# A mixture of experts on one core: a fixed first block for each expert, weights and rows split into high and low parts, router and dispatch in one stage

## The chip, the cores and the metric

The kernel runs on one core of one Trainium2 chip. The metric is the device time of one execution in microseconds (us). Lower is better. The kernel before took 3185.82 us (median of 3 runs, 3181.49 to 3186.29).

## The reference: what is computed

The program is two transformer blocks on 512 tokens (T) of width 1024 (D). The change touches the last part of the first block, a mixture of 16 experts in 4 groups of 4. Each token goes to the best group, and there to its two best experts:

```python
probs = softmax(ht @ w_router); sel = probs + b_router
group_score = top_k(sel.reshape(N, 4, 4), 2)[0].sum(-1); g_idx = argmax(group_score)
_, e_idx = top_k(where(in_group, sel, -inf), 2)         # two experts of the chosen group
gate_w = probs[e_idx] / probs[e_idx].sum()
...
def expert_block(args):
    xb, e = args
    return (silu(xb @ w1[e]) * (xb @ w3[e])) @ w2[e]
ys = lax.map(expert_block, (xs, blk_expert)).reshape(P, D) * slot_w[:, None]
out = segment_sum(ys, slot_tok)
```

w1 (gate) and w3 (up) are 1024 x 512 for each expert, w2 (down) 512 x 1024, all float32: 2 MB each, 6 MB an expert, 96 MB for all 16. The 512 tokens make 1024 entries, 64 an expert in the mean. Around it stand layer norms (`norm_mix`, `norm_ffn_in` ahead, `norm_ffn` behind).

## The kernel before, in words

The program is a row of stages. A stage (`k.stage`) is one block of instructions for each of the five engines, PE (TensorE), DVE (VectorE), ACT (ScalarE), POOL (GpSimd) and SP (SyncE), and the engines meet at its end. Within a stage each engine runs its own instructions in the order written, and waits on semaphores. A DMA is issued by an engine's queue and runs by itself; SP's queue takes the DMAs in the order written, so that a DMA whose wait is not met holds up all those written behind it.

The stages that matter are, in order:

- `norm_ffn_in` (`norm_stage`, L479 and following): a layer norm of x by channel tiles, with sums by PE. Its last step is ACT's `activation(dst[:, c, :], ...)` at L542, eight tiles, which writes `h`.
- `router_stage` (L2056): loads the router's weights, multiplies h with them (64 recorded products at L2080), and finds the two experts of every token by comparing entries pair by pair on DVE (68 small steps, one waiting for the other).
- `dispatch_stage` (L2137): PE counts the entries of each expert and turns h into rows (32 transposes, L2204), ACT copies them (L2211), SP stores them in DRAM (`h_rows`); DVE works out the place of every entry in blocks of 128 rows (`slots`), and the list of the blocks' experts (`plan`); POOL then writes token numbers to these places in DRAM (`slot_token`, eight scatters at L2184).
- `experts_stage` (L2270): a loop over blocks of 128 rows, as many as the plan says; with the drawn inputs there are 17. For one block SP loads its list of tokens (`load_index`) and the expert's three weight matrices, whole, into the three strips of `k.w` (2 MB each, L2305, L2307, L2311); POOL gathers the rows of h (`xg`, L2320); PE turns them (`turn_rows`, L2330), does the gate and up products in plain float32 (L2341), turns the next block's rows, turns the hidden rows (L2346), and does the down product (L2354). ACT computes the sigmoid and copies, DVE multiplies and copies. Each strip of `k.w` is loaded anew when PE is done with it (`gate_done`, `up_done`, `down_done`). ACT stores the result to `y_rows` (L2379).
- `combine_stage` (L2405): POOL gathers the two result rows of every token (L2420), DVE weighs them (L2428), PE turns them back.

Elsewhere in the program products are made differently: a float32 weight tile W is split into a high part (ACT copies it to a shortened float type, `fp32r`) and a low part (DVE subtracts the high part from W), and the product is three products of such parts. The norms, the attention's and the second block's products (`tail` stage: L2948 ACT splits, L3044 DVE splits, L2887 PE multiplies) are examples.

## Time and profile before

| | |
|---|---|
| median of 3 runs | 3185.82 us |
| the profiled execution, its own time | 3187.43 us |
| its span, first to last instruction | 3185.7 us |
| mean granted TensorE clock, of full speed | 0.906 |
| PE busy | 2728.6 us (86%) |
| DVE busy | 1517.8 us (48%) |
| ACT busy | 946.5 us (30%) |
| read from and written to DRAM | 361.11 and 27.80 MB |

The span is cut by stages. The layer norm ahead of the router ends near 1282 us, the first expert product starts at 1363.29 us, the last block's rows are stored at 1761.44 us, and the second block starts behind that. So some 80 us go to the router and the dispatch, and some 398 us to 17 blocks. Busy time is an average over very different stages. Engines' records show when they ran and what ended the wait before; "issue" in the last column means that nothing that the profile shows was waited for.

### The profile page before, as it was taken

Reading aid. Unit: us, or ns where it says so; the run is one execution under the profiler, and the core shown is the slowest. Engines: PE = TensorE matmul, PEld = TensorE weight load, DVE = VectorE, ACT = ScalarE, POOL = GpSimd, SP = SyncE. Lnnn points to the kernel's source line nnn. Section 1 sums busy time; section 2 is a strip of 40 time slices with the busy share of each in tenths; the row PEclk is TensorE's granted clock in tenths of the full one; section 3 lists DMA queues with packets and bytes.
Section 4 is the critical chain, followed back from the end, with each engine's and each line's share of the span. In section 5 each row is a group of like instructions: output and inputs, shape, how many; then the busy total and the mean of one; then the engine's idle time right before and its main releaser. Section 6 shows DMA issues by size and latency. Waiting matters only on the chain. (4 is left out here: it accounts for less than half of the span.)

```text
span 3185.7 us, 32864 instructions
## 1 busy us (share of the span) xinstructions
PE 2728.6 (86%) x12575; PEld 1996.8 (63%) x12575; DVE 1517.8 (48%) x2296; ACT 946.5 (30%) x1497; POOL 61.4 (2%) x161
## 2 busy tenths in 40 slices
PE   7999799678887899389999478899999666899998
PEld 6777687556665775344444234578887665778886
DVE  6778435545656574311111444463344885453334
ACT  4333222224434322111111223353232323353233
POOL 0000000000000000100000100000000000000000
PEclk8999699889887999599999788899999887999999
DMA  7667343211210740088888201123232112222330
GB/s 241 212 218 240 130 155 143 86 53 47 53 34 27 272 151 1 31 325 309 324 304 301 83 26 43 57 71 101 93 101 71 16 30 80 80 79 93 93 106 27
DMA packets 304736, 390.75 MB, mean 123 GB/s; under 512 B 23560, under 2 KB 211451, under 8 KB 304348
## 3 DMA queue, kind: packets, MB, share of 16 engines
q1 hardware_dynamic: 295196, 354.33, 33.7%
q0 software_dynamic: 6960, 25.70, 2.1%
q10 hardware_dynamic: 2448, 8.91, 0.7%
q8 instruction: 89, 1.46, 0.2%
q14 instruction: 43, 0.35, 0.0%
HBM read 361.11 MB, written 27.80 MB: 122 GB/s over the span
## 5 line engine op out<-in xcount | busy, mean ns | idle before, releaser
L2887 PE MATMUL banks<-big,tail_w_parts 128*128 128x512 f32 x1920 | 442.9, 393 | 16.9 <-DVE tail_w_parts L3044 16.9
L2887 PEld LDWEIGHTS banks<-big,tail_w_parts 128*128 128x128 f32 x1920 | 363.3, 189 | 95.0 <-DVE tail_w_parts L3044 17.5
L2887 PE MATMUL banks<-h_parts_second,tail_w_parts 128*128 128x512 f32 x1440 | 333.1, 392 | 12.8 <-DVE h_parts_second L3069 12.8
L1264 PE MATMUL banks<-h_parts,ssm_w_parts 128*128 128x512 f32 x984 | 267.1, 433 | 61.6 <-DVE ys_plain L1535 26.6
L2887 PEld LDWEIGHTS banks<-h_parts_second,tail_w_parts 128*128 128x128 f32 x1440 | 272.5, 189 | 71.2 <-issue 14.4
L3044 DVE TENSOR_TENSOR tail_w_parts<-w_second,tail_w_parts 128x2048 fp32r<-128x2048 f32 x70 | 160.3, 2292 | 283.2 <-ACT tail_w_parts L2948 283.2
L1264 PEld LDWEIGHTS banks<-h_parts,ssm_w_parts 128*128 128x128 f32 x984 | 205.2, 212 | 119.8 <-DVE ssm_w_parts L1514 42.5
L2341 PE MATMUL banks<-w,experts_xt 128*128 128x512 f32 x544 | 238.9, 597 | 0.9 <-DVE experts_xt L2388 0.9
L2948 ACT ACTIVATE tail_w_parts<-w_second 128x2048 fp32r<-128x2048 f32 x70 | 133.8, 1914 | 265.4 <-PE banks L2887 265.3
L2341 PEld LDWEIGHTS banks<-w,experts_xt 128*128 128x128 f32 x544 | 104.2, 192 | 132.6 <-issue 132.6
L601 PE MATMUL banks<-h_parts,ssm_parts 128*128 128x512 f32 x576 | 135.8, 398 | 14.8 <-DVE ssm_parts L590 11.6
L894 PE MATMUL banks<-h_parts,qkv_parts 128*128 128x512 f32 x552 | 145.5, 416 | 3.4 <-SPq L154 3.4
L601 PE MATMUL banks<-h_parts,front_parts 128*128 128x512 f32 x576 | 134.5, 395 | 8.5 <-DVE front_parts L590 6.4
L601 PEld LDWEIGHTS banks<-h_parts,ssm_parts 128*128 128x128 f32 x576 | 110.8, 193 | 39.9 <-DVE ssm_parts L590 12.4
L2354 PE MATMUL banks<-w,experts_ht 128*128 128x512 f32 x272 | 121.3, 599 | 13.1 <-ACT experts_ht L2374 13.1
L601 PEld LDWEIGHTS banks<-h_parts,front_parts 128*128 128x128 f32 x576 | 109.6, 191 | 32.7 <-DVE front_parts L590 6.5
L894 PEld LDWEIGHTS banks<-h_parts,qkv_parts 128*128 128x128 f32 x552 | 106.0, 198 | 36.9 <-issue 11.4
L1099 DVE SCALAR_TENSOR_TENSOR attention_mod_sum<-w,silu_c,attention_mod_sum 128x512 f32<-128x512 f32 x168 | 126.2, 751 | 5.1
L1514 DVE TENSOR_TENSOR ssm_w_parts<-w,ssm_w_parts 128x1024 fp32r<-128x1024 f32 x41 | 50.0, 1225 | 157.4 <-ACT ssm_w_parts L1391 157.4
L3078 DVE TENSOR_TENSOR tail_q<-tail_r 128x512 f32<-128x512 f32 x64 | 41.4, 689 | 160.7 <-ACT tail_r L2971 160.7
L2394 DVE TENSOR_TENSOR experts_t<-banks,experts_sig 128x512 f32<-128x512 f32 x17 | 11.8, 692 | 202.4 <-ACT experts_sig L2370 202.4
L2971 ACT ACTIVATE tail_r<-banks,cols 128x512 f32<-128x512 f32 x64 | 40.5, 685 | 205.9 <-PE banks L2887 205.9
(606 smaller groups left out, 3812.7 us busy)
## 6 DMA issues: line engine op xcount, KB each, us to landing
w_second<-in_mlp_w_dram SPq DMA_DIRECT2D x64, 1024.0 KB, 5.1
w<-in_w_exp_gate_dram SPq DMA_DIRECT2D x17, 2048.0 KB, 8.9
w<-in_w_exp_up_dram SPq DMA_DIRECT2D x17, 2048.0 KB, 8.8
w<-in_w_exp_down_dram SPq DMA_DIRECT2D x17, 2048.0 KB, 10.8
w<-in_w_in_dram SPq DMA_DIRECT2D x65, 512.0 KB, 3.9
w<-in_mod_mix_w_dram SPq DMA_DIRECT2D x24, 1024.0 KB, 5.0
w<-in_mod_ffn_w_dram SPq DMA_DIRECT2D x24, 1024.0 KB, 5.0
w<-in_w_in_dram SPq DMA_DIRECT2D x16, 1024.0 KB, 6.9
```

The source lines that it names most:

```text
L601: mm = pe.matmul(out, self.parts[:, n % 2, w, kk, f * P:(f + 1) * P], x[:, v, kk, :], start=(start and kk == 0 and j == 0), stop=(stop and ...
L894: mm = pe.matmul(ps[:, bank, :], parts[:, j, w, kk, :], k.hp[:, x, kk, :], start=(kk == 0 and n == 0), stop=(kk == KD - 1 and n == 2))
L1099: ins = dve.scalar_tensor_tensor(out=acc, in0=w, scalar=by, in1=acc, op0=ALU.mult, op1=ALU.add)
L1264: mm = pe.matmul(ps[:, t % 2, :], parts[:, t % SPLITS, w, kk, :], k.hp[:, x, kk, :], start=(kk == 0 and j == 0), stop=(kk == KD - 1 and j ...
L1514: dve.tensor_tensor(parts[:, t % SPLITS, 1], raw[:, t % RAWS], parts[:, t % SPLITS, 0].bitcast(F32), ALU.subtract).then_inc(s["w_low"], 1)
L2341: mm = pe.matmul(ps[:, 2 + slot, :], xt[:, kk, :], strip(k, slot)[:, kk, :], start=(kk == 0), stop=(kk == KD - 1))
L2354: mm = pe.matmul(ps[:, 5 + half, :], ht[:, f, :], strip(k, 2, KE)[:, f, half * STRIP:(half + 1) * STRIP], start=(f == 0), stop=(f == KE - 1))
L2887: mm = pe.matmul(ps[:, bank(n, f), :], w_part(n, w)[:, kk, f * P:(f + 1) * P], x[:, v, kk, :], start=(first_chunk(n) and kk == 0 and j == ...
L2948: act.activation(w_part(n, 0), raw_half(k, n), ACT.Copy).then_inc(s["high_done"], 1)
L2971: act.activation(r[:, c % 2, :], ps[:, bank(n, c % HT), :], ACT.Relu, bias=k.cols[:, b1 + at:b1 + at + 1]).then_inc(s["relu_done"], 1)
L3044: dve.tensor_tensor(w_part(n, 1), raw_half(k, n), w_part(n, 0).bitcast(F32), ALU.subtract).then_inc(s["low_done"], 1)
L3078: dve.tensor_tensor(q[:, c % 2, :], r[:, c % 2, :], r[:, c % 2, :], ALU.mult).then_inc(s["squared"], 1)
```

## The change

- **First blocks.** Every expert now has one fixed block of 128 places (its first 128 entries), written out in the program in a loop that is unrolled: `for n in range(NE)`. Entries beyond 128 go to spill blocks, which run behind in a loop as before, with plain float32 products. The places lie in DRAM as `rows[p, n]`, row p of block n.
- **Split.** Each weight matrix is loaded in two halves of 1 MB (`EH = 6` halves an expert: 0 and 1 gate, 2 and 3 up, 4 and 5 down). `high` (ACT) and `low` (DVE) split each half into `expert_parts`; the rows (`high_x`, `low_x`) and the hidden values (`high_hidden`, `low_hidden`) are split as well. The products are three of parts each. There is one set of raw halves (`k.w`) and one set of parts: a half is loaded anew when its `low` is done, and split anew when PE has used its parts.
- **Down product a block behind.** PE runs `down(n - 1)` behind the gate and up products of block n. ACT and DVE split the gate and up halves of expert n+1 ahead of the down halves of expert n, and SP's DMAs stand in an order of their own.
- **Router and dispatch in one stage.** The logits are computed at the end of `norm_ffn_in`, the router's weights and the first expert's halves are loaded in `norm_mix`. Ranks are found with whole comparisons of 4 x 4 entries. Rows of h are scattered by POOL straight to their places in DRAM (eight scatters of 128 rows), and a block's rows are loaded by a plain DMA.

```diff
-NBLK = NE + (TOP * T - NE) // P
+SPILL = (TOP * T - NE) // P
+NBLK = NE + SPILL + 1
...
+            if experts and not logits:
+                experts.load_router(sp)
+                for h in range(EH):
+                    experts.load(sp, 0, h)
...
+            if logits:
+                pe.wait_ge(experts.router_loaded, 32)
+                for c in range(KD):
+                    pe.wait_ge(s["out_done"], c + 1)
+                    pe.matmul(ps[0:NE, 2, :], experts.wr[:, c, :], dst[:, c, :], start=(c == 0), stop=(c == KD - 1))
...
+        order = [(0, h) for h in range(4)]
+        for n in range(NE):
+            order += [(n + 1, h) for h in range(4) if n + 1 < NE] + [(n, h) for h in (4, 5)]
+        self.done = {at: i + 1 for i, at in enumerate(order)}
...
+    def load(self, sp, n, h):
+        if n:
+            sp.wait_ge(self.low_done, self.done[n - 1, h])
+        w = self.k.ins[("w_exp_gate", "w_exp_up", "w_exp_down")[h // 2]][0][n]
+        src = w[h % 2 * KE * P:(h % 2 + 1) * KE * P, :] if h < 4 else w[:, h % 2 * STRIP:(h % 2 + 1) * STRIP]
+        sp.dma_start(self.raw(h).rearrange("p (k n) -> p k n", k=KE), src.rearrange("(k p) n -> p k n", p=P)).then_inc(self.raw_loaded[h], 16)
...
+    def load_x(self, sp, n):
+        sp.dma_start(self.xg[:, n % 2, :], self.rows[:, n, :]).then_inc(self.x_loaded[n % 2], 16)
...
+    def high(self, act, n, h):
+        act.wait_ge(self.raw_loaded[h], 16 * (n + 1))
+        if n and h < 4:
+            act.wait_ge(self.up_used, 4 * (n - 1) + h + 1)
+        elif n:
+            act.wait_ge(self.down_used, 2 * (n - 1) + h - 3)
+        act.activation(self.high_part(h), self.raw(h), ACT.Copy).then_inc(self.high_done, 1)
+
+    def low(self, dve, n, h):
+        dve.wait_ge(self.high_done, self.done[n, h])
+        dve.tensor_tensor(self.low_part(h), self.raw(h), self.high_part(h).bitcast(F32), ALU.subtract).then_inc(self.low_done, 1)
+
+    def products(self, pe, n, h, out, x, first, start, stop):
+
+        pe.wait_ge(self.low_done, self.done[n, h])
+        for kk in range(KE):
+            for j, (v, w) in enumerate(((0, 0), (0, 1), (1, 0))):
+                mm = pe.matmul(out, x[:, v, first + kk, :], self.tile(h, w, kk), start=(start and kk == 0 and j == 0),
+                               stop=(stop and kk == KE - 1 and j == 2))
+        mm.then_inc(self.up_used if h < 4 else self.down_used, 1)
...
+            sp.wait_ge(m.scattered, 16 * 2 * TB)
+            m.load_x(sp, 0)
+            for h in range(2):
+                m.load(sp, 1, h)
+            m.load_x(sp, 1)
+            for h in range(2, 4):
+                m.load(sp, 1, h)
...
-            for j in range(2):
-                for b in range(TB):
-                    pool.indirect_dma_start(m.slot_token, bass.IndirectOffsetOnAxis(ap=m.slots[j][:, b:b + 1], axis=0),
-                                            tokens[:, b:b + 1], None).then_inc(m.tokens_stored, 16)
-            pool.wait_ge(m.tokens_stored, 16 * 2 * TB)
+            for b in range(TB):
+                pool.wait_ge(s["h_copied"], 2 * b + 2)
+                for j in range(2):
+                    pool.indirect_dma_start(k.rows, bass.IndirectOffsetOnAxis(ap=m.slots[j][:, b:b + 1], axis=0),
+                                            ht[:, b, :], None).then_inc(m.scattered, 16)
+            pool.wait_ge(m.scattered, 16 * 2 * TB)
...
+            for n in range(NE):
+                if 1 <= n and n + 1 < NE:
+                    for h in range(4):
+                        m.load(sp, n + 1, h)
+                if n + 2 < NE:
+                    sp.wait_ge(s["x_turned"], n + 1)
+                    m.load_x(sp, n + 2)
+                if n + 1 < NE:
+                    for h in (4, 5):
+                        m.load(sp, n + 1, h)
...
+            def down(n):
+                pe.wait_ge(s["hidden_low"], n + 1)
+                if n:
+                    pe.wait_ge(s["y_copied"], 2 * n)
+                for half in range(2):
+                    m.products(pe, n, 4 + half, ps[:, 5 + half, :], ht, 0, True, True)
...
+            turn(0)
+            for n in range(NE):
+                pe.wait_ge(s["x_low"], n + 1)
+                for slot in range(2):
+                    for h in range(2):
+                        m.products(pe, n, 2 * slot + h, ps[:, 2 + slot, :], xt, h * KE, h == 0, h == 1)
+                if n + 1 < NE:
+                    turn(n + 1)
+                if n:
+                    down(n - 1)
+                pe.wait_ge(s["hidden_done"], n + 1)
                 for f in range(KE):
                     mm = pe.transpose(ps[:, 4, f * P:(f + 1) * P], hidden[:, f * P:(f + 1) * P], k.ident[:])
                 mm.then_inc(s["hidden_turned"], 1)
+            down(NE - 1)
...
+            high_x(0)
+            for n in range(NE):
+                if n:
+                    high_hidden(n - 1)
+                if n + 1 < NE:
+                    m.high(act, n + 1, 0)
+                    m.high(act, n + 1, 1)
+                act.wait_ge(m.up_used, 4 * n + 2)
+                act.activation(sig[:], ps[:, 2, :], ACT.Sigmoid).then_inc(s["sig_done"], 1)
+                if n + 1 < NE:
+                    m.high(act, n + 1, 2)
+                    m.high(act, n + 1, 3)
+                    high_x(n + 1)
+                for half in range(2):
+                    m.high(act, n, 4 + half)
+                    if n:
+                        copy_y(n - 1, half)
+                if n:
+                    store_y(n - 1)
+            high_hidden(NE - 1)
+            copy_y(NE - 1, 0)
+            copy_y(NE - 1, 1)
+            store_y(NE - 1)
...
+            low_x(0)
+            for n in range(NE):
+                if n:
+                    low_hidden(n - 1)
+                if n + 1 < NE:
+                    m.low(dve, n + 1, 0)
+                    m.low(dve, n + 1, 1)
                 dve.wait_ge(s["sig_done"], n + 1)
                 dve.tensor_tensor(t[:], ps[:, 2, :], sig[:], ALU.mult).then_inc(s["gated"], 1)
+                if n + 1 < NE:
+                    m.low(dve, n + 1, 2)
                 dve.wait_ge(s["gated"], n + 1)
+                dve.wait_ge(m.up_used, 4 * n + 4)
+                dve.tensor_tensor(hidden[:], t[:], ps[:, 3, :], ALU.mult).then_inc(s["hidden_done"], 1)
+                if n + 1 < NE:
+                    m.low(dve, n + 1, 3)
+                    low_x(n + 1)
+                for half in range(2):
+                    m.low(dve, n, 4 + half)
+            low_hidden(NE - 1)
```

Two engines show what moves. On SP, in the experts' stage, `w<-in_w_exp_...` are weight loads (their DRAM tensors by name), `experts_index<-slot_token` the load of a token list, `expert_x<-expert_rows` that of a block's rows; ISA rows set registers or semaphores. Before, one round of the loop reads:

```order
L2305 ISA
L2305 DMA w<-in_w_exp_gate_dram 128x8x512
L2307 DMA w<-in_w_exp_up_dram 128x8x512
L2298 ISA
L2298 DMA experts_index<-slot_token 128x1
L2310 ISA
L2311 DMA w<-in_w_exp_down_dram 128x4x1024
```

After, from the end of the routing stage into the experts' stage (a row with x2 is the two halves of a matrix), SP has:

```order
L2115 DMA expert_x<-expert_rows 128x1024
L2112 DMA w<-in_w_exp_gate_dram 128x4x512 x2
L2115 DMA expert_x<-expert_rows 128x1024
L2112 DMA w<-in_w_exp_up_dram 128x4x512 x2
L146 UNCONDITIONAL_BRANCH
L2326 UNCONDITIONAL_BRANCH
L153 ISA x10
L2115 DMA expert_x<-expert_rows 128x1024
L2112 DMA w<-in_w_exp_down_dram 128x4x512 x2
L2112 DMA w<-in_w_exp_gate_dram 128x4x512 x2
L2112 DMA w<-in_w_exp_up_dram 128x4x512 x2
```

The last four rows are the pattern of every further round: the down halves of expert n+1 now stand ahead of the gate and up halves of expert n+2, and the rows of a block behind those. On DVE, before, one round of the loop reads:

```order
L2394 TENSOR_TENSOR experts_t<-banks,experts_sig 128x512
L2396 REGISTER_ALU
L2398 TENSOR_TENSOR experts_hidden<-experts_t,banks 128x512
L2386 REGISTER_ALU
L2388 COPY experts_xt<-banks 128x512
L2400 ISA
L2401 ISA
L2402 COPY experts_y<-banks 128x512
```

After, one round of DVE reads so; the 128x2048 rows are `low`, first of the gate halves (x2), then of the up halves (one and one), and behind `expert_xt` those of the down halves (x2) of the expert before:

```order
L2127 TENSOR_TENSOR expert_parts<-w,expert_parts 128x2048 x2
L2513 TENSOR_TENSOR experts_t<-banks,experts_sig 128x512
L2127 TENSOR_TENSOR expert_parts<-w,expert_parts 128x2048
L2518 TENSOR_TENSOR experts_hidden<-experts_t,banks 128x512
L2127 TENSOR_TENSOR expert_parts<-w,expert_parts 128x2048
L2497 TENSOR_TENSOR expert_xt<-banks,expert_xt 128x1024
L2127 TENSOR_TENSOR expert_parts<-w,expert_parts 128x2048 x2
L2502 TENSOR_TENSOR expert_ht<-banks,expert_ht 128x512
```

DVE gains six subtractions of 128x2048 for each expert, and the two of the down halves stand last in the round, ahead of the hidden rows' low part of the next. On PE, the 24 float32 products of a block (16 at L2341, 8 at L2354) become 72 products of parts, and the down products moved ahead of the hidden rows' transposes.

## Rows read from the trace of the kernel before

**Rows 1.** Page, part 1: busy time and share of the span by engine.
```profile
PE 2728.6 (86%) x12575; PEld 1996.8 (63%) x12575; DVE 1517.8 (48%) x2296; ACT 946.5 (30%) x1497; POOL 61.4 (2%) x161
```

**Rows 2.** Timeline of one expert block: start, length, engine, line, operation, [idle before].
```profile
1402.80 1.04 PE L2330 MATMUL banks<-ident,experts_xg 128*128 128x128 f32 x8
...
1403.75 0.66 PE L2346 MATMUL banks<-ident,experts_hidden 128*128 128x128 f32 x4
...
1404.52 0.60 ACT L2374 ACTIVATE experts_ht<-banks 128x512 f32<-128x512 f32 x1
...
1405.17 7.13 PE L2354 MATMUL banks<-w,experts_ht 128*128 128x512 f32 x16 [0.77 <-ACT experts_ht L2374]
...
1412.14 13.90 PE L2341 MATMUL banks<-w,experts_xt 128*128 128x512 f32 x32
...
1412.44 0.69 DVE L2402 COPY experts_y<-banks 128x512 f32<-128x512 f32 x1 [7.87 <-PE banks L2354]
```

**Rows 3.** Page, part 5: groups of instructions, busy us, mean ns of one, idle.
```profile
L2887 PE MATMUL banks<-big,tail_w_parts 128*128 128x512 f32 x1920 | 442.9, 393 | 16.9 <-DVE tail_w_parts L3044 16.9
...
L3044 DVE TENSOR_TENSOR tail_w_parts<-w_second,tail_w_parts 128x2048 fp32r<-128x2048 f32 x70 | 160.3, 2292 | 283.2 <-ACT tail_w_parts L2948 283.2
...
L2341 PE MATMUL banks<-w,experts_xt 128*128 128x512 f32 x544 | 238.9, 597 | 0.9 <-DVE experts_xt L2388 0.9
...
L2948 ACT ACTIVATE tail_w_parts<-w_second 128x2048 fp32r<-128x2048 f32 x70 | 133.8, 1914 | 265.4 <-PE banks L2887 265.3
```

**Rows 4.** Windows: busy us of PE, PEld, DVE, ACT, POOL, then PEclk, DMA share, GB/s.
```profile
1188.00:1191.00 3.00, 0.64 (x4) 0.56 (x3) 0.48 (x1) 1.32 (x4) 0.49 (x2) 0.50 0.00 0
1191.00:1194.00 3.00, 2.64 (x6) 2.15 (x7) 3.00 (x6) 3.00 (x7) 0.00 (x0) 0.50 0.02 5
1194.00:1197.00 3.00, 3.00 (x13) 2.40 (x12) 2.46 (x4) 1.94 (x2) 0.00 (x0) 0.92 0.00 0
1419.00:1420.00 1.00, 1.00 (x4) 0.51 (x3) 0.00 (x0) 0.00 (x0) 0.00 (x0) 1.00 1.03 422
```

**Rows 5.** DMA issues, 1000 to 1900 us: count, KB each, median us to landing.
```profile
merge_ssm_ada_ring<-in_w_ada_dram SPq DMA_DIRECT2D x16, 1024.0 KB, 5.1
...
h_rows<-dispatch_ht SPq DMA_DIRECT2D x4, 512.0 KB, 2.6
```

**Rows 6.** Timeline from the last norm to the first expert product.
```profile
1276.39 5.75 ACT L542 ACTIVATE h<-norm_ffn_in_xc,mod 128x512 f32<-128x512 f32 x8 [0.76 <-DVE norm_ffn_in_xc L518]
...
1286.14 13.84 PE L2080 MATMUL banks<-router_wr,h 128*128 128x16 f32 x64 [11.89 <-DMA router_br<-in_b_router_dram]
...
1300.34 0.23 DVE L2100 TENSOR_TENSOR router_sel<-banks,router_red 128x64 f32<-128x64 f32 x1
...
1322.71 6.07 PE L2204 MATMUL banks<-ident,h 128*128 128x128 f32 x32
...
1328.97 0.53 DVE L2246 TENSOR_TENSOR dispatch_passed<-dispatch_end,dispatch_block_no 1x368 f32<-1x368 f32 x1
...
1330.93 1.13 POOL L2184 DMA_INDIRECT slot_token<-dispatch_tokens,slots  x1 [14.28 <-DVE plan L2251]
...
1339.98 0.96 POOL L2184 DMA_INDIRECT slot_token<-dispatch_tokens,slots  x1 [0.30 <-issue]
...
1349.71 0.34 SPq L2298 DMA_DIRECT2D experts_index<-slot_token  x1
...
1360.45 1.97 PE L2330 MATMUL banks<-ident,experts_xg 128*128 128x128 f32 x8 [31.67 <-DMA experts_xg<-h_rows,experts_index]
...
1363.29 1.22 PE L2341 MATMUL banks<-w,experts_xt 128*128 128x512 f32 x1 [0.87 <-DVE experts_xt L2388]
```

**Rows 7.** Timeline of the combining stage: last store, last gather, its rows' first use.
```profile
1761.44 0.34 ACTq L2379 DMA_DIRECT2D y_rows<-experts_y  x1
...
1777.54 0.94 POOL L2420 DMA_INDIRECT combine_rows<-y_rows,slots  x1 [0.30 <-issue]
...
1782.98 0.75 DVE L2428 TENSOR_SCALAR combine_rows<-combine_rows,weights 128x1024 f32<-128x1024 f32 x1 [0.79 <-DMA combine_rows<-y_rows,slots]
```

More of the change, by code:

```diff
@@ L2058, in router_stage, with routing_stage @@
+def routing_stage(k, m):
     ps = k.ps
     GR = NE // EG
-    with k.stage("router", "loaded", "logits_done", "vec_step", "exp_done") as (block, s, sb):
-        wr = sb("wr", [P, KD, NE])
-        br = sb("br", [P, NE])
-        probs, sel = sb("probs", [P, TB, NE]), sb("sel", [P, TB, NE])
-        rank, cmp = chosen, sb("cmp", [P, TB, NE])
-        top = sb("top", [P, TB, NE])
-        score, grank, gcmp = sb("score", [P, TB, GR]), sb("grank", [P, TB, GR]), sb("gcmp", [P, TB, GR])
-        red = sb("red", [P, TB])
+    BIG = float(2 * NBLK * P)
+    with k.stage("routing", "consts_ready", "logits_copied", "logits_turned", "exp_done", "vec_step", "chosen_ready", "pos_done", "h_turned", "h_copied",
+                 "slots_ready") as (block, s, sb):
+        lt = sb("logits", [NE, T])
+        chosen, share = sb("chosen", [P, TB, NE]), sb("share", [P, TB, NE])
+        probs, sel, top = sb("probs", [P, TB, NE]), sb("sel", [P, TB, NE]), sb("top", [P, TB, NE])
+        above, even = sb("above", [P, TB * GR, EG, EG]), sb("even", [P, TB * GR, EG, EG])
+        score, grank = sb("score", [P, TB, GR]), sb("grank", [P, TB, GR])
+        red = sb("red", [P, TB])
+        earlier, later = sb("earlier", [P, P]), sb("later", [P, EG, EG])
+        number, back = sb("number", [P, NE]), sb("back", [P, NE])
+        spill_no = sb("spill_no", [1, SPILL])
+        ones = sb("one_each", [P, NE])
+        cnt, over, end, late = (sb(n, [P, NE]) for n in ("cnt", "over", "end", "late"))
+        passed_by, pos, q, slot, low, cmp = (sb(n, [P, TB, NE]) for n in ("passed_by", "pos", "q", "slot", "low", "cmp"))
+        g = [sb(f"g{j}", [P, TB]) for j in range(2)]
+        passed = sb("passed", [1, SPILL, NE])
+        plan_f = sb("plan_f", [1, SPILL + 1])
+        ht = m.plain[:, 8:10].rearrange("p h n -> p (h n)").rearrange("p (b d) -> p b d", b=TB)
@@ L2192, in _ @@
             for b in range(TB):
[L2193 to L2199 removed]
+                mm = pe.transpose(ps[:, 1, b * NE:(b + 1) * NE], lt[:, b * P:(b + 1) * P], k.ident[0:NE, 0:NE])
@@ new lines, in _ @@
+            step(dve.tensor_tensor(sel[:], probs[:], every(m.br), ALU.add))
+            dve.wait_ge(s["consts_ready"], 8)
+            rank_entries(step, dve, grouped(chosen), above[:], even[:], grouped(sel), later[:])
+            step(dve.tensor_scalar(chosen[:], chosen[:], float(TOP), None, ALU.is_lt))
+            step(dve.tensor_tensor(top[:], sel[:], chosen[:], ALU.mult))
+            step(dve.tensor_reduce(score[:], top[:].rearrange("p b (g n) -> p b g n", n=EG), AX.X, ALU.add))
+            rank_entries(step, dve, grank[:], above[:, 0:TB], even[:, 0:TB], score[:], later[:])
@@ L2221, in _ @@
+            step(dve.reciprocal(red[:], red[:]))
+            step(dve.tensor_tensor(share[:], share[:], over_all(red[:]), ALU.mult))
+            step(dve.memset(passed_by[:, 0, :], 0.0))
             dve.wait_ge(s["pos_done"], 1)
-            step(dve.tensor_copy(cnt[:], ps[:, 1, 0:NE]))
-            step(dve.tensor_scalar(used[:], cnt[:], 0.0, None, ALU.is_gt))
+            total = ps[:, 7, 0:TB * NE].rearrange("p (b n) -> p b n", b=TB)
+            for b in range(TB):
+                step(dve.tensor_tensor(passed_by[:, b + 1, :] if b + 1 < TB else cnt[:], passed_by[:, b, :], total[:, b, :], ALU.add))
@@ new lines, in _ @@
+            step(dve.tensor_tensor_scan(end[:], ones[:], over[:], 0.0, ALU.mult, ALU.add))
+            step(dve.tensor_tensor(late[:], end[:], over[:], ALU.subtract))
+            step(dve.tensor_tensor(late[:], late[:], back[:], ALU.add))
+            step(dve.scalar_tensor_tensor(out=slot[:], in0=pos[:], scalar=float(NBLK), in1=every(number), op0=ALU.mult, op1=ALU.add))
+            step(dve.scalar_tensor_tensor(out=slot[:], in0=q[:], scalar=float(1 - P * NBLK), in1=slot[:], op0=ALU.mult, op1=ALU.add))
@@ L2271, in experts_stage @@
+            step(dve.tensor_reduce(plan_f[:, 0:SPILL], passed[:], AX.X, ALU.add))
+            step(dve.tensor_scalar(plan_f[:, 0:SPILL], plan_f[:, 0:SPILL], float(NE - 1), None, ALU.min))
+            step(dve.tensor_copy(plan_f[:, SPILL:], end[0:1, NE - 1:NE]))
+            step(dve.tensor_copy(m.plan[:], plan_f[:]))
+            for h in range(4):
+                m.low(dve, 0, h)
 def experts_stage(k, m):
@@ L2408, in combine_stage @@
     with k.stage("combine", "weighed", "turned", "scaled", "vec_step", "added") as (block, s, sb):
-        rows = [sb(f"rows{j}", [P, TB, D]) for j in range(2)]
+        rows = [m.plain[:, 2 * j:2 * j + 2].rearrange("p h n -> p (h n)").rearrange("p (b d) -> p b d", b=TB) for j in range(2)]
         t = sb("t", [P, 2, T])
```

441 lines of the change are left out of this document (214 added, 227 removed).

## The prediction

> **What bounds the kernel now.** I read the page's busy times first [rows 1]: PE is busy for 86% of the span, the other engines for half or less. That average says nothing of a stage, so I went on to the timeline of the stages that the change touches. In the experts' loop [rows 2] the reader is to see PE's records standing one behind the other: gate and up products 13.90 us, the next rows' transposes, the hidden rows' transposes, the down product 7.13 us, with one pause of 0.77 us. These pieces add up to some 23 us, and 17 rounds in the 398.2 us from 1363.29 [rows 6] to 1761.44 [rows 7] are 23.4 each, the slow first one included. PE is the bound there, and the loads are hidden. Ahead of it [rows 6] the reader is to see the opposite: from 1282.14 (the end of ACT's last norm step, 1276.39 + 5.75) to 1363.29 PE hardly works; small DVE steps, POOL's scatters and two trips through DRAM follow one another. That is 81 us.
>
> **The front part.** The logits are now eight float32 products of 512 columns behind the norm's tiles. Such a product is two records of 13.90 / 32 = 0.434 us [rows 2], so 0.87 us: from 1277.2 they end at 1284.1. At half clock they would end at 1291; the clock is what the trace doesn't fix here, and I take the full one and keep 7 us as the late end. A stage's change, ACT's copy and four transposes bring DVE's first step to 1287. The 68 router steps become 21, most of them of the 0.23 us size (0.25 with its gap); the four comparisons of 256 entries and their sum are bounded by 0.23 (64 elements) and 0.53 (368) [rows 6], I take 0.42. With ACT's exponential that is 6.3 us, to 1293.3. PE's 32 transposes (6.07 us) lie beside them; the two counting products then wait for both, to 1294.7. Some 25 steps lead to the places: 6.1 us, 1300.8. POOL's eight scatters start at 1301.1 and are spaced (1339.98 - 1330.93) / 7 = 1.29 us, the last at 1310.2. A scatter of whole rows is not in the trace. Gathered rows of the same size are used 5.4 us behind their issue [rows 7]; the token scatter's follower comes 9.7 us behind (1349.71 - 1339.98). I take 5.4, which moves the same bytes, and keep 4.3 us as the late end: 1315.6. The first block's rows (512 KB) land between 2.6 and 5.1 us later [rows 5], I take 3.9. Transposes 1.97, then high and low part of 1024 columns, about half of 1.91 and of 2.29 [rows 3] with gaps: first product at about 1324.5 instead of 1363.29. **Gain 39 us**, between 27 and 42.
>
> What costs nothing here: the weights of the first expert are loaded in the norm stages, in which SP has nothing else to do; their four subtractions on DVE (9.2 us) lie beside the scatters. The zeroing of the rows grows from 23 to 24 blocks, early in the program beside PE's products; were it not hidden, a 24th of it would show, below 2 us.
>
> **The loop, by engine.** A product of parts is 442.9 / 1920 = 0.23 us [rows 3], so 72 of them are 16.6 us against 24 x 0.87 = 20.8: PE would need 18.3 us a block with the transposes instead of 23.1, and there are 16 blocks. But DVE gets six subtractions of 2.29 [rows 3], 13.8 us, and with rows and hidden values 17.1; ACT six copies of 1.91, 11.5, and with the rest 15. A block moves 6.29 MB of weights and 1.05 MB of rows; at the 422 GB/s of [rows 4] that is 17.4 us. By any one of them a round would take 18 to 19.5.
>
> **The loop, by its longest chain.** They don't overlap, and the order on SP says why. The raw halves exist once. Gate and up halves of expert n+1 are free after their `low` early in DVE's round n, but SP first waits for the down halves of expert n, whose `low` is last in that round. So all six loads leave in one burst when DVE's round ends, and DVE's next round starts with a gate half that is third in it. Let 0 be the end of the first down half's `low`:
>
> - SP issues load 4; alone, 1 MB lands 5.1 us behind its issue [rows 5], of which 2.5 are its bytes at 422 GB/s. Load 5 is issued at 2.3 and lands at 7.6, the first gate half at 10.1, the next ones at 12.6, 15.1, 17.6. The result rows of the block before are stored about then, 0.52 MB, 1.2 us at that rate, partly ahead of the burst: 10.1 to 11.3, I take 10.9.
> - ACT's high part: 1.91, to 12.8.
> - DVE from there is the bound, as its pieces (2.29) and the two products (0.69 each [rows 2]) are slower than the loads come: low, low, product, low, product, low, rows' low part (1.2), and the first down half's low: 5 x 2.29 + 2 x 0.69 + 1.2 = 14.0; gaps and one short wait for ACT 0.7. End 27.5.
>
> **A round is 27.5 us**; without the store and the gaps it is 10.1 + 1.9 + 14.0 = 26.0, with all of the store and 1 us of gaps 28.3. PE, with 18 us of work, stands idle for some 9 us of each round; it isn't late anywhere, since its products start at -2.3 and its down product ends near 14, long before the parts are written anew.
>
> Skill and trace differ on one term. A microsecond of [rows 4] shows 422 GB/s from DRAM. The Trainium skill, SBUF — State Buffer (A bandwidth-pool intuition that's wrong), gives about 358 GB/s between HBM and a core. By that figure, as an estimate, 1 MB would take 2.9 us and a round 28.8, which over 14 rounds would add 18 us to my sum.
>
> **Ends of the loop.** From the first product to the end of the first down half's low of round 0: the products (10.3 us, and 3 for the slow clock after idling), the wait for expert 1's halves, which are loaded only behind the scatters, then ACT's last high, DVE's low, rows, low: 23.8 us. Then 14 rounds: 385. From there to the last store: products of expert 15 to 8.0, down product of expert 14 to 13.1, the last down halves split to 17.4, down product 15 to 23.3, copies and the store until ACT goes on at 27. The inputs give one expert over 128 entries (172; the next has 126), which is why 17 blocks ran: one spill block, in plain float32 with nothing beside it. Its rows and weights are loaded by then; copies 1.2, gate and up 13.9, and from there to the copied result as before, 1402.80 to 1413.13 [rows 2], 10.3: 52.8 in all. Sum 23.8 + 385 + 52.8 = 461.6 against 398.2: **loss 63 us**. Behind the last store nothing changes.
>
> **Sum.** -39 + 63 = +24 on the profiled execution's 3187.4 us (span 3185.7): 3212. That execution is 1.6 us above the median of the runs, so **3210 us**; with the ends of front and round (14 x -1.5, 14 x +0.8, -3, +11), 3187 to 3233.
>
> **Rivals.**
> 1. *The loads don't wait for each other's place* (ends faster). If gate and up halves came as soon as their buffers are free, DVE or the transfers would set the round, about 19.5 with gaps: 3210 - 14 x 8 = 3098. It decides as soon as a gate half lands before DVE's round is over. For it: every engine's sum is below 20 us, and the SP queue is the only obstacle. Against it: the order of SP's rows after the change and the order in which `low` counts, both fixed in the program.
> 2. *The chain holds, but is shorter*: latency of a load in a full queue less than 5.1, a round of 25: 3175. For it: 5.1 was measured for loads that start on an idle queue. Against it: bytes and DVE's 14 us alone are 23.4.
> 3. *PE falls back to half clock.* In [rows 4] PE idles at 1188 to 1191, the granted clock is 0.50 (1.2 GHz) there and when it starts again, and is back at 0.92 only in the window from 1194. Idling 9 us in each round, it could pay that at each start: 3 us of work at half speed, which its slack takes. Only if it stayed slow would 72 x 0.46 + 3 = 36 us be a round: 3330. The Trainium skill, TensorE: Matmul & The Clock Gate (HAM oscillation), tells of such a kernel, in which waits for data bring the low clock back at every piece; the rows show the fall, but also that products restore it.
> 4. *The front gains less* (half clock for the logits, late scatters): 3221, inside the range.
>
> **Chances.** Forecast with rival 4: 0.68. Rival 1: 0.12. Rival 2: 0.14, a third each below, within and above no change. Rival 3: 0.06. The runs tell 0.2% (6 us) from no change. Faster 0.12 + 0.05 = 0.17, same 0.05, slower 0.78. The range reaches to rival 2's lower part and somewhat above the forecast's end: 3165 to 3245, leaving out rivals 1 and 3.
>
> **What would show it.** In the profile after: the first expert product near 1324; rounds of 27 to 28 us; SP's six weight loads in one cluster per round, and the DMA near zero for some 9 us of it; DVE idle about 10 us before the first `low` of a round, released by ACT's high part, and ACT idle before that for a load; PE idle for some 8 us before the hidden rows' transposes. A single spill block of about 27 us at the end. Wrong would be rounds near 20 us or loads spread over the round; rounds of 34 us and more with a granted clock near 0.5 would be rival 3.

## The result, and the profile after

| | before | after |
|---|---|---|
| median of the runs, us | 3186.06 (3181.49 to 3188.05) | 3220.88 (3218.03 to 3227.23) |
| profiled execution, its span, us | 3187.4, 3185.7 | 3218.6, 3216.8 |
| PE busy, granted clock over the span | 86%, 0.906 | 84%, 0.891 |
| last norm step to first expert product, us | 81.2 | 47.3 |
| first expert product to last store, us | 398.2 | 466.9 |

The changed kernel takes 1.0114 times as long [1.0094, 1.0134]: 35 us more, where 24 were forecast. The front part gained 33.9 us and the loop lost 68.7.

The front part first, from the timeline of all engines (start, length, engine, line, operation, [idle before]); it answers to [rows 6]:

```profile
1274.03 5.75 ACT L541 ACTIVATE h<-expert_parts_plain,mod 128x512 f32<-128x512 f32 x8 [0.76 <-DVE expert_parts_plain L522]
...
1274.99 9.95 PE L512 MATMUL banks<-h,router_w 128*16 128x512 f32 x16 [3.10 <-ACT h L541]
...
1286.31 0.23 DVE L2238 TENSOR_REDUCE routing_red<-banks 128x4 f32<-128x64 f32 x1 [8.10 <-PE banks L2200]
...
1288.17 0.42 DVE L2061 TENSOR_TENSOR routing_above<-routing_sel 128x256 f32<-128x256 f32 x1
...
1300.16 1.11 POOL L2192 DMA_INDIRECT expert_rows<-expert_parts_plain,slots  x1 [13.84 <-DVE slots L2286]
1301.58 0.99 POOL L2192 DMA_INDIRECT expert_rows<-expert_parts_plain,slots  x1 [0.30 <-issue]
...
1302.57 8.90 DVE L2127 TENSOR_TENSOR expert_parts<-w,expert_parts 128x2048 fp32r<-128x2048 f32 x4
1302.87 2.82 POOL L2192 DMA_INDIRECT expert_rows<-expert_parts_plain,slots  x1 [0.30 <-issue]
1306.00 1.90 POOL L2192 DMA_INDIRECT expert_rows<-expert_parts_plain,slots  x1 [0.31 <-issue]
1308.20 1.89 POOL L2192 DMA_INDIRECT expert_rows<-expert_parts_plain,slots  x1 [0.30 <-issue]
1310.40 1.90 POOL L2192 DMA_INDIRECT expert_rows<-expert_parts_plain,slots  x1 [0.30 <-issue]
1312.61 0.96 POOL L2192 DMA_INDIRECT expert_rows<-expert_parts_plain,slots  x1 [0.31 <-issue]
1313.87 0.96 POOL L2192 DMA_INDIRECT expert_rows<-expert_parts_plain,slots  x1 [0.30 <-issue]
1317.46 0.34 SPq L2115 DMA_DIRECT2D expert_x<-expert_rows  x1
...
1322.76 1.94 PE L2361 MATMUL banks<-ident,expert_x 128*128 128x128 f32 x8 [29.05 <-PEq L146]
1324.74 1.02 ACT L2426 ACTIVATE expert_xt<-banks 128x1024 fp32r<-128x1024 f32 x1 [26.57 <-PE banks L2361]
1325.79 1.23 DVE L2497 TENSOR_TENSOR expert_xt<-banks,expert_xt 128x1024 fp32r<-128x1024 f32 x1 [14.32 <-ACT expert_xt L2426]
```

The reader is to see two things: that the small steps cost what was forecast (256 entries 0.42 us), and that the scatters do not. The first three start 1.3 to 1.4 us apart, as in [rows 6]; then DVE subtracts four times, 2.2 us each, and the third to sixth scatter take 1.9 to 2.8 us instead of 0.96 and start about one per subtraction, 1302.87 to 1310.40; the last two are 1.26 apart again. The logits (L512) took 9.95 us instead of the forecast's 6.9: the granted clock was 0.50 from 1276 to 1280 us and 1.00 only from 1282.

One round of the loop, the one in which expert 6's down halves are loaded, in the same view (PE, DVE, ACT, SP; weight loads of PE not shown):

```profile
1485.07 2.57 SPq L2112 DMA_DIRECT2D w<-in_w_exp_down_dram  x2
1487.17 0.68 DVE L2502 TENSOR_TENSOR expert_ht<-banks,expert_ht 128x512 fp32r<-128x512 f32 x1
1487.69 1.06 SPq L2112 DMA_DIRECT2D w<-in_w_exp_gate_dram  x2
1488.79 4.63 SPq L2112 DMA_DIRECT2D w<-in_w_exp_up_dram  x2
1493.47 2.44 SPq L2115 DMA_DIRECT2D expert_x<-expert_rows  x1
1496.56 1.92 ACT L2123 ACTIVATE expert_parts<-w 128x2048 fp32r<-128x2048 f32 x1 [11.12 <-DMA w<-in_w_exp_gate_dram]
...
1498.52 2.29 DVE L2127 TENSOR_TENSOR expert_parts<-w,expert_parts 128x2048 fp32r<-128x2048 f32 x1 [10.67 <-ACT expert_parts L2123]
...
1506.87 1.11 PE L2383 MATMUL banks<-ident,experts_hidden 128*128 128x128 f32 x4 [3.53 <-DVE experts_hidden L2518]
...
1510.46 4.48 DVE L2127 TENSOR_TENSOR expert_parts<-w,expert_parts 128x2048 fp32r<-128x2048 f32 x2
1510.60 3.35 PE L2134 MATMUL banks<-expert_parts,expert_xt 128*128 128x512 f32 x7 [2.62 <-DVE expert_xt L2497]
...
1512.77 0.37 SPq L2112 DMA_DIRECT2D w<-in_w_exp_down_dram  x1
```

This is the forecast's chain, piece by piece: all six loads leave between 1485.07 and 1493.4, the first gate half lets ACT go on 11.5 us behind the first issue, DVE 2.0 us later, and 14.25 us of DVE's work lead to the next burst: 27.7 us. Over all rounds the bursts start at 1349.39 and, 14 rounds on, at 1732.00: 27.33 us each. The waits from 1345 to 1735 (us in total, times, longest) name the same links, and the windows below them (columns as in [rows 4]) show the idle transfers and the clock:

```profile
ACT expert_parts L2123 <- DMA w<-in_w_exp_gate_dram: 163.8, 28, 12.0
DVE expert_parts L2127 <- ACT expert_parts L2123: 153.7, 32, 11.6
...
PE banks L2383 <- DVE experts_hidden L2518: 55.7, 14, 5.5
```

```profile
1400.00:1600.00 200.00, 153.71 (x609) 122.29 (x610) 119.83 (x74) 102.00 (x80) 0.00 (x0) 0.83 0.72 265
...
1488.00:1489.00 1.00, 1.00 (x3) 0.75 (x3) 0.00 (x0) 0.00 (x0) 0.00 (x0) 0.50 0.94 350
1489.00:1490.00 1.00, 1.00 (x5) 0.79 (x4) 0.00 (x0) 0.00 (x0) 0.00 (x0) 0.94 1.05 406
1508.00:1509.00 1.00, 0.00 (x0) 0.00 (x0) 1.00 (x1) 1.00 (x1) 0.00 (x0) 0.50 0.00 0
```

No engine is busy for more than 77% of these 200 us; in the kernel before, PE was busy for 192 of the same 200. The clock falls to 0.50 (1.2 GHz) at the end of PE's wait from 1503.3 to 1506.9, stays there through the next wait, and in this round is back some 6 us after the products start at 1482.90. Two of the forecast's signs came out smaller: PE waits 4.0 us (55.7 / 14) for the hidden rows instead of some 8, as its products take longer at the low clock, and the transfers rest for some 7 us of the round instead of 9.

The end of the stage, PE's records (the spill block's gate and up products answer to the 13.90 us of [rows 2]):

```profile
1729.83 13.55 PE L2134 MATMUL banks<-expert_parts,expert_xt 128*128 128x512 f32 x48 [2.22 <-DVE expert_xt L2497]
1743.22 5.62 PE L2134 MATMUL banks<-expert_parts,expert_ht 128*128 128x512 f32 x24
...
1753.82 8.03 PE L2134 MATMUL banks<-expert_parts,expert_ht 128*128 128x512 f32 x24 [4.55 <-DVE expert_ht L2502]
...
1766.76 16.79 PE L2403 MATMUL banks<-w,expert_xt_plain 128*128 128x512 f32 x32 [2.19 <-ACT expert_xt_plain L2471]
```

Three pieces of work follow a wait of PE and take 2.4 to 2.9 us longer than the same work without one: 13.55 us against 11.16 (e1_order's loop), 8.03 against the 5.62 just above, 16.79 against the 13.90 of [rows 2]. The last store is at 1793.96.

### The profile page after: what moved, and what is told of

It reads as the page before. It is cut to its first block and busy times, and to the rows that moved or that the text cites. A ratio compares the mean times of both kernels' runs of the same rounds, so it can differ in the third digit from the quotient of the medians.

```text
span 3216.8 us, 32824 instructions
## 1 busy us (share of the span) xinstructions
PE 2694.0 (84%) x12891; PEld 2077.3 (65%) x12891; DVE 1730.6 (54%) x2355; ACT 1113.3 (35%) x1593; POOL 47.7 (1%) x145
## 5 line engine op out<-in xcount | busy, mean ns | idle before, releaser
L2127 DVE TENSOR_TENSOR expert_parts<-w,expert_parts 128x2048 fp32r<-128x2048 f32 x96 | 218.1, 2287 | 166.9 <-ACT expert_parts L2123 166.9
L2123 ACT ACTIVATE expert_parts<-w 128x2048 fp32r<-128x2048 f32 x96 | 183.1, 1914 | 195.2 <-DMA w<-in_w_exp_gate_dram 163.8
L2134 PE MATMUL banks<-expert_parts,expert_xt 128*128 128x512 f32 x768 | 216.5, 450 | 38.0 <-DVE expert_xt L2497 38.0
L2134 PEld LDWEIGHTS banks<-expert_parts,expert_xt 128*128 128x128 f32 x768 | 170.4, 224 | 83.5 <-DVE expert_xt L2497 44.2
L890 PEld LDWEIGHTS banks<-h_parts,qkv_parts 128*128 128x128 f32 x552 | 105.9, 198 | 36.8 <-issue 11.4
## 6 DMA issues: line engine op xcount, KB each, us to landing
w<-in_w_exp_up_dram SPq DMA_DIRECT2D x32, 1024.0 KB, 13.5
```

The lines of the kernel that those rows point to most:

```text
L890: mm = pe.matmul(ps[:, bank, :], parts[:, j, w, kk, :], k.hp[:, x, kk, :], start=(kk == 0 and n == 0), stop=(kk == KD - 1 and n == 2))
L2123: act.activation(self.high_part(h), self.raw(h), ACT.Copy).then_inc(self.high_done, 1)
L2127: dve.tensor_tensor(self.low_part(h), self.raw(h), self.high_part(h).bitcast(F32), ALU.subtract).then_inc(self.low_done, 1)
L2134: mm = pe.matmul(out, x[:, v, first + kk, :], self.tile(h, w, kk), start=(start and kk == 0 and j == 0), stop=(stop and kk == KE - 1 and j ...
```

## The experiments

All kernels are the changed one with the edit shown; "before" is the kernel before, run beside them (medians 3186.46 and 3185.8, and 3186.06 for e7_order_late_end).

**The order of the loads (e1_order).** Theory: a round is long because SP waits for the down halves' places before it issues gate and up halves whose places are long free. Rival: the queue or an engine sets 27 us anyway.

```diff
-                if 1 <= n and n + 1 < NE:
-                    for h in range(4):
-                        m.load(sp, n + 1, h)
                 if n + 2 < NE:
                     sp.wait_ge(s["x_turned"], n + 1)
                     m.load_x(sp, n + 2)
+                    for h in range(4):
+                        m.load(sp, n + 2, h)
```

> The changed kernel with one edit: SP loads the rows of block n+2 and the gate and up halves of expert n+2 ahead of the down halves of expert n+1. Theory (the round is a chain: burst of six loads, then the split of what it brings): without the burst the round falls from 27.3 us to what the busiest resource allows, DVE 17.1 us or 7.3 MB of transfers 18 to 19, so 19 to 20.5; the kernel takes 3220 - 14 x 7.5 = some 3115 us. Rival (the transfers or the port to the SBUF are the bound, the order doesn't matter): 26 to 27.5 a round, 3205 to 3220. Rival (PE at half clock becomes the bound once rounds are short): a round of 30 or more.

Measured: **3086.63 us**, ratio to before 0.9685 [0.9669, 0.9702], 134 us less than after. The loads no longer leave in one burst, and the result rows of two blocks are stored 17.7 us apart:

```profile
1480.85 3.71 SPq L2112 DMA_DIRECT2D w<-in_w_exp_down_dram  x2
...
1481.73 0.34 ACTq L2439 DMA_DIRECT2D expert_rows<-experts_y  x1
...
1487.12 3.58 SPq L2112 DMA_DIRECT2D w<-in_w_exp_gate_dram  x2
...
1492.29 4.00 SPq L2112 DMA_DIRECT2D w<-in_w_exp_up_dram  x2
...
1499.42 0.34 ACTq L2439 DMA_DIRECT2D expert_rows<-experts_y  x1
```

The window in its loop:

```profile
1400.00:1600.00 200.00, 200.00 (x954) 166.66 (x953) 185.81 (x115) 161.64 (x124) 0.00 (x0) 1.00 1.05 409
```

Nothing but the place of four loads in SP's program is different, no wait is removed and no byte less is moved, and 9.6 us a round are gone. So the order was the cause. The forecast of 19 to 20.5 us a round and 3115 us was too careful: the pieces overlap better than I took.

**Half the bytes (e5_half_loads).** If the round is the chain, its load piece scales with bytes, and nothing else does.

```diff
-        sp.dma_start(self.raw(h).rearrange("p (k n) -> p k n", k=KE), src.rearrange("(k p) n -> p k n", p=P)).then_inc(...)
+        sp.dma_start(self.raw(h).rearrange("p (k n) -> p k n", k=KE)[:, :KE // 2, :],
+                     src[:KE // 2 * P, :].rearrange("(k p) n -> p k n", p=P)).then_inc(...)
```

> The changed kernel, in which each load of an expert's half brings only the first 128x1024 of its 128x2048 values (512 KB instead of 1 MB); ACT, DVE and PE work on all of the buffer, so one half of each weight matrix is left out of the computation. My theory: a round is a chain of three loads in one queue (down, down, first gate half), ACT's high part and then DVE's 14 us, and only the first piece has bytes in it. 512 KB land 2.6 us behind their issue on an idle queue, each further one 1.25 us later at 422 GB/s, so the first gate half lands 5.1 to 6.3 us into the round instead of 10.1 to 11.3, and a round is 22 to 23.5 us instead of 27.33: total 3221 - 14 x 4.6 = 3157 (3150 to 3170). Rival: the round is set by what the engines do and by waits among them, the loads only fill it: no change, 3221, as DVE's, ACT's and PE's instructions are the same.

Measured: 3165.98 us, ratio 0.9934 [0.9917, 0.9952]. The round shrank, but by 3.5 us and not 4.6: its 14 rounds, from 1347.76 to 1680.98, average 23.8 us, just above the 22 to 23.5 expected. From a burst's first issue to ACT's first high part it is 8.4 us on average (7.6 to 9.7) against 11.4 after (10.0 to 12.4); DVE's piece is 13.5 against 14.0:

```profile
1465.07 2.57 SPq L2112 DMA_DIRECT2D w<-in_w_exp_down_dram  x2
...
1467.68 0.98 SPq L2112 DMA_DIRECT2D w<-in_w_exp_gate_dram  x2
...
1473.25 3.72 ACT L2124 ACTIVATE expert_parts<-w 128x2048 fp32r<-128x2048 f32 x2 [9.14 <-DMA w<-in_w_exp_gate_dram]
```

The two down loads still hold SP for 2.57 us, and the gate half is used 5.6 us behind its issue. Leaving out half of the bytes took 3.0 us from the chain's load piece. If the other half is worth as much, which is an estimate, bytes are some 6 of the 11.4 us, and issue and latency the other 5.4. The forecast had 7.5 us of bytes in the three loads, another 0.8 for the stored rows, and only 2.6 for the rest. The rival (no change) is out: ACT, DVE and PE did all of their work.

**What bounds the kernel once the order is changed (e6_order_half_loads, e8_order_short_low, e9_order_two_products).** Each is e1_order with one resource relieved: half the bytes as above; DVE's subtraction over 1024 of 2048 columns; two products of parts instead of three.

```diff
-        dve.tensor_tensor(self.low_part(h), self.raw(h), self.high_part(h).bitcast(F32), ALU.subtract).then_inc(self.low_done, 1)
+        half = slice(0, KE * STRIP if n == 0 else KE * STRIP // 2)
+        dve.tensor_tensor(self.low_part(h)[:, half], self.raw(h)[:, half], ...[:, half], ALU.subtract).then_inc(self.low_done, 1)
...
-            for j, (v, w) in enumerate(((0, 0), (0, 1), (1, 0))):
+            for j, (v, w) in enumerate(((0, 0), (0, 1))):
```

> The kernel with the other order of loads (3086.6 us, rounds of 17.7 us), with the same halved loads (half of each weight matrix left out). With the other order PE is busy for 200 of 200 us, DVE for 186 and the transfers stand at 409 GB/s, so three theories fit 17.7 us. If the transfers set the round, it falls until PE or DVE hold it, to 17.0 to 17.5, with PE below 100% busy, and the total to 3078 to 3084. If PE sets it, as I think: rounds stay at 17.7, PE stays at 100% and the total within 3 us of 3086 but for what the loop's entry gains (some 3 to 5 us).

> The kernel with the other order of loads, in which DVE subtracts only half of each 128x2048 tile from expert 1 on (the other half of the low parts is left out): 6 x 1.1 us less on DVE a round, 17.1 to 10.5 us. If DVE sets the rounds of 17.7 us, they fall to what the transfers allow, 17.4 us at 422 GB/s, or to PE's; if PE does, as I think, they stay at 17.7 us, PE at 100% busy, total 3084 to 3088.

> The kernel with the other order of loads, in which PE makes two of the three products of parts of each tile (the product of the rows' low parts with the weights' high parts is left out): 24 products of 0.23 us less in each round, 17.7 to 12.2 us of PE. If PE sets the rounds of 17.7 us, they fall, but only to the next bound: 7.34 MB at 409 to 422 GB/s are 17.4 to 17.9 us, DVE 17.1 with gaps 17.5; so 17.4 to 17.9 us and the total within 5 us of 3086, with PE below 75% busy. A round well below 17 us would say that the transfers can go faster than 422 GB/s and DVE's work shorter than it reads.

Measured, one run each: 3080.74, 3080.93 and 3066.68 us. The first two keep rounds of 17.73 us between result stores; the third has 17.9 us (1457.87 to 1475.76). The windows, in this order:

```profile
1400.00:1540.00 140.00, 140.00 (x666) 116.31 (x665) 130.54 (x79) 113.34 (x88) 0.00 (x0) 1.00 0.73 236
```

```profile
1400.00:1540.00 140.00, 140.00 (x666) 116.31 (x665) 81.88 (x80) 113.39 (x88) 0.00 (x0) 1.00 1.05 409
```

```profile
1400.00:1540.00 140.00, 112.19 (x478) 89.40 (x477) 128.99 (x80) 111.52 (x87) 0.00 (x0) 0.89 1.05 410
```

With 236 GB/s instead of 409, or DVE at 58%, the round stays at 17.73 and PE at 100%: neither the transfers nor DVE set it, PE does. With PE relieved (80% busy, where I expected less than 75) the round does not get shorter, so something else stands within about 1% of PE. It fits the transfers: 7.34 MB take 17.9 us at 410 GB/s, and ACT waits for loads for 18.0 of the 140 us. But DVE is at 92% there, and no run relieves one of the two in that kernel, so which of them holds the 17.9 us is read from the trace and not shown. The totals of single runs say little: e6_order_half_loads' last norm step ends 11.4 us earlier than e1_order's, and e8_order_short_low's total is 3 us below its range of 3084 to 3088. The 20 us by which the last kernel beats e1_order are not rounds: its first product comes 14.65 us earlier, because the last norm step ended 14.6 us earlier (1265.37 + 5.75 against 1279.96 + 5.75) in stages that no edit touches, and its loop from first product to last store is 9.2 us shorter (321.6 against 330.8), at its ends. My 5 us bound on that total failed for it. In the profiles of the changed kernel and its variants, whose code is the same up to there, that norm step ends anywhere from 1271.1 to 1287.8 us; single runs say nothing finer than such drifts.

**The scatters (e2_late).** Theory: DVE's subtractions hold POOL's scatters up. The edit makes DVE wait for a small POOL instruction behind the eighth scatter before it subtracts for expert 0.

```diff
+            pool.memset(note[:], 0.0).then_inc(s["issued"], 1)    # behind the eighth scatter
...
+            dve.wait_ge(s["issued"], 1)
             for h in range(4):
                 m.low(dve, 0, h)
```

> The changed kernel with one edit: DVE starts its four subtractions for expert 0 only when POOL has issued the eighth scatter. Theory (POOL's making of a scatter stands still while DVE subtracts two tiles of the SBUF): all eight scatters are spaced 1.27 us, the last starts 4.7 us earlier against the first (9.0 us instead of 13.7), and the first product comes some 4 us earlier, 43 instead of 47 us behind the last norm step. Rival (writing 512 KB of rows in 4 KB pieces takes 1.9 to 2.8 us each, the queue is full): spacing and first product stay as they are.

Measured: 3221.91 us in one run, which can't be told from after's 3220.88. In the trace the eight scatters are evenly spaced:

```profile
1303.57 1.11 POOL L2193 DMA_INDIRECT expert_rows<-expert_parts_plain,slots  x1 [13.83 <-DVE slots L2288]
...
1306.28 0.96 POOL L2193 DMA_INDIRECT expert_rows<-expert_parts_plain,slots  x1 [0.30 <-issue]
...
1312.61 0.96 POOL L2193 DMA_INDIRECT expert_rows<-expert_parts_plain,slots  x1 [0.30 <-issue]
```

9.0 us from first to last instead of 13.7, with the same scatters and the same bytes: the cause of the longer ones is DVE's work beside them. From the end of the last norm step to the first product it is 44.6 us instead of 47.3, so 2.7 of the 4.7 us arrive there. The other 2.0 are lost behind the scatters: SP's load of rows follows the last one by 4.3 us here and by 3.6 in the changed kernel, and PE starts on these rows 6.6 us behind their issue instead of 5.3. Why they come later is open.

**The clock (e3_warm).** Theory: the low clock costs only where PE has no slack, at the end. The edit fills PE's waits with small products into a bank that nobody reads.

```diff
+                if n:
+                    filler(pe, 12)        # ahead of the wait for the rows' low part
...
+                filler(pe, 20)            # ahead of the wait for the hidden values
...
+            filler(pe, 12)                # ahead of and behind the last down product
```

> The changed kernel with products of two constant tiles into an unused bank of the PSUM, 20 behind each down product and 12 ahead of each wait for the rows' low part, 24 around the last down product; nothing reads them. They keep PE busy in its pauses. Theory (the rounds have slack on PE, the 9 us that the end of the stage takes beyond the forecast are the low clock): rounds stay at 27.3 us, the end of the stage from the last full round to the last store shrinks from 62 us to 53 to 57, the kernel takes 5 to 9 us less than the changed one, some 3213. Rival (the clock sets the rounds too): rounds shrink by 2 us or more, the kernel takes 3190 or less. Rival (the clock costs nothing anywhere): 3220.

Measured: 3218.19 us, ratio 1.0097 [1.008, 1.0113], which does not differ from after's. The clock in the loop rose as intended:

```profile
1400.00:1600.00 200.00, 183.69 (x1061) 160.55 (x1061) 119.37 (x74) 103.72 (x82) 0.00 (x0) 0.98 0.70 259
```

The rounds did not shorten, they took 27.8 us (389.7 / 14, bursts at 1349.30 and 1739.01). From the last burst to the last store it is 56.8 us instead of 62.0: the last down product 5.74, the spill block's products 14.00. So 5.1 us come back at the end and 7 go in the rounds. In the rounds the products took 11.1 to 11.3 us, as at full clock, and the mean round was none the shorter: the low clock did not set it. ACT waited longer for the gate halves, 172.7 us instead of 163.8 over the 14 rounds, and 2.1 us less for the up halves, which together is the 0.5 us a round. Why these loads came later beside the fillers is open.

**Both edits (e4_order_late), and with fillers at the end only (e7_order_late_end).**

> Both edits of the two kernels named order and late: SP's order and DVE's subtractions behind the scatters. Theory: their gains add, some 4 us below the kernel with the order alone. Rival (the scatters don't collide with DVE): as the order alone.

> The kernel with both edits (other order of loads, expert 0's subtractions behind the scatters; 3082.7 us), with 18 filler products ahead of the last expert's down product and 10 behind it, where PE waits 4.55 and 3.9 us and comes back at half clock: the last down product 8.49 us, the spill block's gate and up products 17.01 us. My theory (the low clock behind those waits costs 2.8 and 3.1 us, and PE has no slack there): 5.6 and 14 us with the fillers, total 3077 (3075 to 3079). Rival: the fillers delay as much as the clock gives back, as in the kernel with fillers in all rounds: 3081 to 3084.

Measured: 3082.7 us, ratio 0.9686 [0.9661, 0.9712], and 3083.86, ratio 0.9673 [0.966, 0.9687]. The forecast of 3075 to 3079 for the second was missed, and its total lies in the range of its rival. In place, though, each edit does what it should: last norm step to first product is 44.7 us in both, against 46.8 in e1_order. In the second kernel the records that were 8.49 and 17.01 us in the first are:

```profile
1623.85 5.75 PE L2134 MATMUL banks<-expert_parts,expert_ht 128*128 128x512 f32 x24 [0.53 <-DVE expert_ht L2510]
...
1635.37 13.99 PE L2411 MATMUL banks<-w,expert_xt_plain 128*128 128x512 f32 x32 [2.66 <-ACT expert_xt_plain L2479]
```

and first product to last store is 327.4 us instead of 332.8. In e1_order, which has no fillers either, it is 330.8 and the same two records are 7.19 and 15.69 us, so what the low clock costs at the end differs from one execution to the next by up to 2.6 us. In the totals none of this can be seen: the intervals of all three reordered kernels overlap, and in the profiles of the last two the norm step ahead ends at 1277.6 and at 1287.8 us. All three beat the kernel before by about 3.2%.

## Why the prediction was right

Its sign and mechanism held, and its range; the forecast was 11 us low.

- **The round**, its main term: 27.5 us forecast, 27.33 measured over 14 rounds. The chain is the forecast's, link by link; that the sum is within 0.2 us is in part luck, as a piece too small and one too large cancel (first gate half 10.9 against 11.4 on average, high part 1.9 against 2.0, DVE's work 14.7 against 14.0). The cause, loads held up in SP's program order, is shown by e1_order: that one edit takes the round to 17.7. e5_half_loads shows that the 10.9 was made up wrongly, too: with the forecast's 2.5 us of bytes in each load, halved loads would have brought the gate half at 5.1 to 6.3 us or, from the measured 11.4, at 7.6; it came at 8.4, so less of it is bytes and more is issue and latency.
- **The loop's entry**: 23.8 forecast, 22.3 measured.
- **The loop's end** was mis-sized: 52.8 forecast, 62.0 measured, the larger of the two misses. The forecast counted PE's pieces there at full clock; the gate and up products of expert 15, the last down product and the spill block's products took 2.4 to 2.9 us each more than that, 7.7 in all. Another 0.9 us is no clock: the forecast took 10.3 us for 48 products, where its own 0.23 us each gives 11.0 and e1_order 11.16. (Its pieces from there to the end, 27 + 1.2 + 13.9 + 10.3, make 52.4 and not 52.8.) The forecast did see this as its rival 3 and argued that slack takes it. That holds in the 14 rounds; at the end the same pieces are the critical path. Keeping PE busy gave back 5.1 us there in e3_warm, and 5.4 against e4_order_late (3.4 against e1_order) in e7_order_late_end.
- **The front part** was mis-sized by 5 us: 39 forecast, 33.9 measured. "Their four subtractions on DVE (9.2 us) lie beside the scatters" was the step that failed: it counted them as free, and they cost the scatters 4.7 us, as e2_late shows; of these, 2.7 us came back at the first product when they were moved. The rest nearly cancels: DVE's first step comes 1.7 us later than forecast, as the logits ran in part at half clock (the forecast's late end, rival 4), SP's load sooner behind the last scatter (3.6 us against 5.4), and its rows are there later (5.3 us against 3.9). The Trainium skill, SBUF — State Buffer (SBUF: two separate sides), has the rule that I did not apply: DVE and GpSimd share a port pair which is locked for a whole instruction, also by a DVE operation with two SBUF inputs against a GpSimd one that reads SBUF. The trace agrees: the scatters go at the pitch of the subtractions, 2.2 us, and at 1.27 us when these are moved (e2_late).
- **The bandwidth**: the forecast took 422 GB/s from one microsecond and weighed it against the 358 of the Trainium skill, SBUF — State Buffer (A bandwidth-pool intuition that's wrong). The reordered kernel holds 409 GB/s over 200 us, so the trace's figure was the better one here.
- **Rivals**: 1 (round near 19.5, 3098) did not happen, but it is what the kernel does once the order is changed, at 17.7 and 3087. 2 did not happen: the round was 27.33 us and not 25, and the down halves, first in each burst, landed 5.8 us behind their issue in the median, not below 5.1. 3 happened in kind: the 48 records of gate and up products take 12.6 to 14.1 us in every round where they take 11.2 at a full clock. It cost nothing in the rounds: those of e3_warm, with products of 11.2 us, are not shorter (27.8 us).
- **Sum**: in the profiled executions -33.9 + 68.7 = +34.8, and the other stages give back 3.6. Of these, 2.4 lie ahead of the last norm step, which is less than that point moves between executions; nothing is to be read from them. The profiled execution is 2.2 us below the median of its kernel's runs.

## What to carry to other kernels

That every engine's sum for a block is below 19 us says nothing of the round when one queue issues the loads: list the queue's program in order, with the wait in front of each issue, and ask which ready load stands behind a wait for another buffer. Put the loads in the order in which their places come free, not in the order in which their data belong together. A low clock behind waits is free in rounds with slack and must be counted where PE's pieces are on the path, at a loop's end; and a small GpSimd step that starts a chain should not run beside long two-input DVE work.

## What the runs showed of the hardware

- Indirect scatters on POOL start 1.27 us apart alone (e2_late), and 2.2 us apart (records of 1.90 us instead of 0.96, the first 2.82) while DVE subtracts 128x2048 float32 tiles of 2.2 us (the changed kernel).
- 409 to 410 GB/s are sustained between DRAM and SBUF over 140 to 200 us, reads of weights and rows and stores of rows together, with one core running (e1_order, e8_order_short_low, e9_order_two_products).
- Halving the loads from 1 MB to 512 KB did not shorten the issue of the first two of a burst, which hold SP for 2.57 us in both; the last two, the up halves, hold it for 1.0 to 1.5 us instead of 3.2 to 5.2 (e5_half_loads).
- PE's low clock comes back in every round: the 48 records of a gate and up product take 12.6 to 14.1 us in each of them, against 11.2 us in the reordered kernel at a full clock. Small products in PE's waits lift the mean clock over 200 us of the loop from 0.83 to 0.98 (e3_warm).
